# A chunked RWKV-7 scan on one core: another order of evictions, sigmoids and branch-A products

## What was changed

Two products of each branch-A block move: k = 0, 1 of block i now stand in step i behind the next C, ahead of SU, and k = 2, 3 in step i + 1 ahead of U. So the branch begins in step 0 (with its wait on `w2_in`), and two products are left behind the loop where there were four. In step 6 the first two stand behind Y; in step 7 they are those of block 7, in bank 5. ScalarE copies y ahead of the second turns, and makes the sigmoids of steps 1 and 2 between the evictions of W and U. VectorE gates block i - 1 in step i behind B instead of at the start of step i + 1.

```diff
--- before.py
+++ after.py
@@ -1020,10 +1020,8 @@
                     transposed(0, 1)
                 if not last:
                     Bq(i + 1)
-                if i == 1:
-                    pe.wait_ge(sem("w2_in"), 16)
                 if i:
-                    for k in range(2):
+                    for k in range(2, 4):
                         att_branch(7, i - 1, k)
                 U(i, 1)
                 U(i, 0)
@@ -1031,12 +1029,19 @@
                     C_with_turns(i + 1)
                 if i > 5:
                     gn_transposed(i - 2)
-                if i:
-                    for k in range(2, 4):
-                        att_branch(7, i - 1, k)
+                if i == 0:
+                    pe.wait_ge(sem("w2_in"), 16)
+                if last:
+                    pe.wait_ge(sem("B_out"), after(i, 1))
+                if i != STEPS - 2:
+                    for k in range(2):
+                        att_branch(5 if last else 7, i, k)
                 if not last:
                     SU(i)
                 Y(i)
+                if i == STEPS - 2:
+                    for k in range(2):
+                        att_branch(7, i, k)
                 if i < STEPS - 2:
                     transposed(i + 1, 1)
 
@@ -1058,7 +1063,7 @@
                                      start=(k == 0 and e == 0), stop=(k == 3 and e == 1))
                 return ins
 
-            for k in range(4):
+            for k in range(2, 4):
                 att_branch(5, 7, k)
             gn_transposed(6)
             pe.wait_ge(sem("Y_out"), STEPS)
@@ -1474,6 +1479,9 @@
                 for d in (1, 0):
                     if i:
                         moved_one(Wt, "W", 2 * i + 2 - d, 2, 0, d)
+                if i in (1, 2):
+                    act.wait_ge(sem("gates_in"), 16)
+                    gate_sigmoid(0, i - 1)
                 for d in (1, 0):
                     moved_one(Ut, "U", 2 * i + 2 - d, 2, 0, d)
                 if i == 0:
@@ -1483,15 +1491,12 @@
                 if i > 4:
                     gn_square(i - 1)
                     gn_root(i - 1)
-                if i < STEPS - 2:
-                    T_out(i + 1, 1)
                 if i < STEPS // 2:
                     act.wait_ge(sem("Y_mm"), i + 1)
                     fn(yv[:, i:8 - i:7 - 2 * i], by(psum[:, 1024:2048], 2)[:, :, 256:512].rearrange("p d (m v) -> p d m v", m=PAIRS),
                        ACT.Copy).then_inc(sem("Y_out"), 1)
-                if i in (1, 2):
-                    act.wait_ge(sem("gates_in"), 16)
-                    gate_sigmoid(0, i - 1)
+                if i < STEPS - 2:
+                    T_out(i + 1, 1)
             gn_square(7)
             gn_root(7)
 
@@ -1890,12 +1895,12 @@
 
             for i in range(STEPS):
                 last = i == STEPS - 1
-                if i > 1:
-                    att_gated(i - 2, 7)
                 if not last:
                     C_out(i + 1, 0)
                     for d in range(DIRS):
                         B_out(i + 1, d)
+                    if i:
+                        att_gated(i - 1, 7)
                 if i > 4:
                     gn_centre(i - 1)
                 if not last:
```

## The program it belongs to

```python
def _wkv7_step(S, inp):
    w, kd, v, nkk, kka, r = inp
    sa = jnp.einsum('dbhvk,dbhk->dbhv', S, nkk)
    S = S * w[..., None, :] + sa[..., None] * kka[..., None, :] + v[..., None] * kd[..., None, :]
    y = jnp.einsum('dbhvk,dbhk->dbhv', S, r)
    return S, y
...
att = windowed_attention(q, k, v, attn_sink[l]) @ w_br_attn[l]
rw = rwkv7_bidir(feat, ...) @ w_br_rwkv[l]
g_att, g_rw = jnp.split(jax.nn.sigmoid(gl), N_BRANCH, axis=-1)
mixed = (g_att * att + g_rw * rw) @ w_out[l]
...
moe = expert_choice_moe(h, router_w[l], w_gate, w_up, w_down)   # the second half, after the scan
```

## The kernel as it stood

| what | us |
|---|---|
| time, median of 3 runs (lowest, highest) | 1536.81 (1536.27, 1539.05) |
| the profiled execution: its own time / its span | 1536.35 / 1534.6 |
| TensorE busy (share of the span) | 1393.4 (91%) |
| ScalarE / VectorE busy | 218.2 / 449.5 |
| scan, step 0 to the last y | about 376.3 to 485.5 |
| one ScalarE sigmoid of 128x2048 (and its table load) | 1.91 (1.28) |
| one copy of y on ScalarE / one eviction of turns | 0.59 / 0.60 |
| two of branch A's products in a full-clock step | 1.91 |
| `w_br_attn` load, issue to landing | 8.0 |
| VectorE's last scaling of the group norm ends / TensorE's outer products of branch B begin | 499.62 / 500.29 |

### Profiler output for the unedited kernel

The page is one execution under the profiler, slowest core; times in us unless marked ns, Lnnn a source line. Parts: engine busy times, 40 slices in busy tenths (PEclk is TensorE's granted clock), DMA queues, the critical chain, the costliest instruction groups (busy, mean ns, idle before and its releaser), DMA issues.

```text
span 1534.6 us, 21666 instructions
## 1 busy us (share of the span) xinstructions
PE 1393.4 (91%) x9315; PEld 656.5 (43%) x9315; DVE 449.5 (29%) x813; ACT 218.2 (14%) x444; POOL 39.1 (3%) x45
## 2 busy tenths in 40 slices
PE   4999999999799995999999799899899989889888
PEld 1444544446676553453353253253253343243332
DVE  2799654842246415102102102102101101101102
ACT  2035003332232011110010010010010010010002
POOL 2001230000000000000000000000000000000000
PEclk9999999999999996999999999999999999999999
DMA  9953142272205438999999999999999999999996
GB/s 346 360 198 110 56 110 83 83 191 80 104 4 205 145 162 340 391 388 430 428 427 428 428 428 429 430 427 429 429 429 428 429 429 427 429 429 429 428 426 252
DMA packets 92279, 483.49 MB, mean 315 GB/s; under 512 B 36187, under 2 KB 53677, under 8 KB 62517
## 3 DMA queue, kind: packets, MB, share of 16 engines
q1 hardware_dynamic: 92157, 482.49, 77.6%
q10 hardware_dynamic: 56, 0.01, 0.0%
HBM read 470.93 MB, written 10.50 MB: 314 GB/s over the span
## 4 chain that ended last, share of the span: by engine, by line
PE 67%; DMA 26%; DVE 2%; issue 2%; ACT 1%; POOL 1%; SPq 1%; DVEq 0%; POOLq 0%; ACTq 0%
PE psum L1186 16%; DMA arena<-in_exp_w_up_dram 14%; DMA arena<-in_exp_w_gate_dram 11%; PE psum L606 10%; PE psum L1203 10%; PE psum L694 7%; PE psum L1153 4%; PE psum L1085 4%; PE psum L1008 2%; PE psum L1294 2%; DMA arena<-in_ada_w_dram 1%; PE psum L1223 1%; PE psum L818 1%; PE psum L741 1%; PE psum L773 1%
## 5 line engine op out<-in xcount | busy, mean ns | idle before, releaser
L1186 PE MATMUL psum<-arena 128*64 128x512 f32 x2048 | 472.3, 618 | 72.3 <-DMA arena<-in_exp_w_up_dram 55.4
L1186 PEld LDWEIGHTS psum<-arena 128*64 128x64 f32 x2048 | 163.8, 142 | 373.1 <-issue 372.5
L1203 PE MATMUL psum<-arena 128*64 128x512 f32 x960 | 208.9, 593 | 7.1 <-issue 5.4
L606 PE MATMUL psum<-arena 128*128 128x512 f32 x336 | 147.5, 599 | 1.4 <-DVE arena L1640 1.4
L1203 PEld LDWEIGHTS psum<-arena 128*64 128x64 f32 x960 | 80.8, 137 | 129.6 <-issue 129.4
L694 PE MATMUL psum<-arena 128*128 128x512 f32 x256 | 122.0, 610 | 0.0
L606 PEld LDWEIGHTS psum<-arena 128*128 128x128 f32 x336 | 63.8, 192 | 82.3 <-issue 79.7
L2017 DVE TENSOR_TENSOR arena<-arena,psum 128x512 f32<-128x512 f32 x32 | 19.8, 681 | 261.1 <-PE psum L1186 261.1
L2031 DVE TENSOR_TENSOR arena<-psum,arena 128x1024 f32<-128x1024 f32 x7 | 8.6, 1224 | 251.9 <-PE psum L1203 251.9
L1542 ACT ACTIVATE arena<-psum,arena 128x128 f32<-128x128 f32 x64 | 24.3, 457 | 327.3 <-PE psum L1153 327.3
L2009 DVE TENSOR_TENSOR arena<-arena,psum 128x512 f32<-128x512 f32 x32 | 19.8, 681 | 168.2 <-ACT arena L1551 168.2
(11 more groups left out here) (282 smaller groups left out, 1101.1 us busy)
## 6 DMA issues: line engine op xcount, KB each, us to landing
arena<-in_exp_w_gate_dram SPq DMA_DIRECT2D x64, 2048.0 KB, 23.8
arena<-in_exp_w_up_dram SPq DMA_DIRECT2D x60, 2048.0 KB, 26.1
arena<-in_exp_w_down_dram SPq DMA_DIRECT2D x58, 2048.0 KB, 26.9
arena<-in_ada_w_dram SPq DMA_DIRECT2D x24, 1024.0 KB, 10.0
arena<-in_w_in_dram SPq DMA_DIRECT2D x16, 1024.0 KB, 5.8
arena<-in_exp_w_down_dram SPq DMA_DIRECT2D x12, 1024.0 KB, 24.9
arena<-in_exp_w_up_dram SPq DMA_DIRECT2D x8, 1024.0 KB, 8.3
arena<-in_x_dram SPq DMA_DIRECT2D x2, 2048.0 KB, 8.6
```

Source lines behind the costliest of these rows:

```text
L606: ins = mm(bank(b % 4), by(w_ring[g % 2], KC)[:, k, j * P:(j + 1) * P], by(hT, KC)[:, k, :], start=(k == 0), stop=(k == KC - 1))
L1186: ins = mm(bank(4 * kind + n)[e * 64:(e + 1) * 64, :], by(xeT, KC)[:, k, e * 64:(e + 1) * 64], by(home(j + e, first), 2)[:, r, n * 512:(n ...
L1203: ins = mm(bank(4 + n)[e * 64:(e + 1) * 64, :], by(hidT, FBLK)[:, 4 * kk + b, e * 64:(e + 1) * 64], by(ring[(j + e) % RING], 4)[:, b, n * ...
```

## Expected

The prediction took TensorE to bound the scan. Its terms, -4.8 - 1.3 - 2.4 + 1.9 - 0.7 = -7.3 us, with everything later moving along, gave 1529.5 us, range 1525.5 to 1533.8.

## On the chip

The edit hardly moved the run time (-0.44%).

The changed kernel takes 1530.45 us (median of 9 runs, 1527.53 to 1534.74); the kernel before took 1536.81 us in 9 runs beside them. The ratio is 0.9956 with a 95% interval of 0.9942 to 0.9970: 0.44% faster; the medians lie 6.36 us apart. The profiled execution took 1527.53 us and is the fastest of the nine; its span is 1525.8 us. Of its lead, 1.3 us had come up before the scan began, so in what follows the scan is measured from its own start.

A forecast was written before the change was run, and what follows sets the result against it.

The forecast's parts named there:

- The gap of 1.2 us goes at the ends of steps 0 to 3: Ends of scan steps 0 to 3: with y copied under the turns, TensorE's wait of about 1.2 us goes, 4.8 us.
- The sigmoid out of the way: End of step 1: the first sigmoid no longer holds back the gating that branch A's next block awaits, 1.3 us less.
- Step 7, 1.4 us of waits and 1.0 us of low clock: Step 7: products behind Y of step 6 and earlier gating fill 1.4 us and spare 1.0 us of low clock.
- Step 0 costs 1.9 us: Step 0: branch A's wait for weights falls mostly under the standing 3.51 us gap; only two products charged, 1.9 us more.
- Behind the loop 0.7 us come back: Behind the loop: removing two products returns only 0.7 us, as VectorE's group norm ends 0.7 us before TensorE's outer products.

## Review

### Why the prediction was right in its sum and wrong in one step

The forecast was 1529.5 us, made of -7.3 us; measured were 1530.45 us against 1536.81, so -6.36 us between the medians, and -7.45 us in the two traces between the start of the scan and the mixing of the two branches. Here W, U, SU and Y are TensorE's products of a step, in this order, SU makes the state's update and Y the output, and "the state of step 1" is the moment at which VectorE finishes that update.

The main cause stands: TensorE bounds the scan, and the change fills or takes away its waits between steps. Two of its parts were undone one at a time. With the turns (transposes for the next step) evicted ahead of y again the kernel took 1533.99 us and lost 3.55 us in the trace; with the first products of branch A's block 6 ahead of SU instead of behind Y it took 1532.84 us and lost 4.03 us. The third part is the end of step 1: even with the turns first again, the stretch from the state of step 1 to that of step 2 fell from 14.97 to 13.10 us. No run moved the sigmoid and the gating back by themselves; that they are the cause is read from the 1.81 us that TensorE waited there for the gating before, and no longer does. Up to the state of step 1, 1.98 us were lost: 3.55 + 4.03 + 1.87 - 1.98 = 7.47 us. That this meets 7.45 so closely is partly chance: the trace with block 6's products ahead of SU was already 0.56 us later at the state of step 5, ahead of the change made in it.

- *The gap of 1.2 us goes at the ends of steps 0 to 3, 4.8 us.* Right for the three steps 1 to 3, which gave 1.38, 1.22 and 1.40 us when the exchange alone was undone, and wrong for step 0. **This is the step that failed.** At the end of step 0 another wait stood close behind the eviction: TensorE reached W of step 1 earlier and stood still there, for 0.92 us in the changed kernel and for 3.96 us with the exchange made alone in the kernel before, at places where the program awaits no other engine. In the latter the loss in step 0 and at the sigmoid ate everything, and the time didn't move (ratio 1.0000, 0.9986 to 1.0014).
- *The sigmoid out of the way, 1.3 us.* Measured 1.87 us (14.97 to 13.10). The forecast took a step of 12.30 us, 12.04 of them busy, as step 4 and as the measure of a step without the gap; in the trace this is step 5, and step 4 took 13.10 us, gap included. That leaves the argument as it is, since VectorE adds y ahead of step 5.
- *Step 7, 1.4 us of waits and 1.0 us of low clock.* Measured 3.33 us, under-sized by 0.9 us. I had given a share to the gating done earlier; with the group of two products put back ahead of SU the stretch from step 5's state to Y of step 7 took 28.90 us against 28.77 before, so on balance the group's place carries all of it. The earlier gating did remove a wait of 0.46 us, but then the stop in W of step 7 grew from 1.86 to 2.66 us. The group behind Y covers VectorE's eviction of y and the stop is 1.66 us, and the products behind it keep the full clock: two products took 3.51 us at a granted clock of 0.53 with the group ahead, 1.91 us with it behind. The Trainium skill, "Advanced Engine Details and Errata", Clock Domains, has TensorE's array go down to 1.2 GHz when idle; the 0.53 of 2.4 GHz agrees.
- *Step 0 costs 1.9 us, since the wait for the weights falls under a stop that is there anyway.* The stop inside Y of step 0 did vanish: 3.51 us before, none after. But the weights landed after 9.1 us, not 8.0, the products took 3.63 us at half clock, and step 1's state came 1.98 us later. Set against the 1.2 us that the end of step 0 was to give back, the stretch is 1.3 us worse than forecast. Starting the branch in step 1 instead didn't avoid it: step 1's state then came another 1.25 us later, and the time was the same (1530.97 us).
- *Behind the loop 0.7 us come back of the two products removed.* Measured 0.17 us: TensorE now waits 1.5 us for VectorE's group norm ahead of its first products of branch B, where it had waited for nothing. The forecast had looked for this wait at branch B's later products.

So the sum came out near by luck: misses of +1.3 us in step 0 and +0.5 us behind the loop were set off by 0.9 us in step 7 and about 1.0 us that the stretch from the state of step 1 to that of step 5 gave beyond the forecast.

What these stops are can be read from the traces in large part. The eight traces have 18 stops of 0.8 us or more at places where the program awaits no other engine. Each stands behind TensorE's matmul number 2368, 2495, 2622, 2749 or 4784 of 9315, the first four 127 apart; the one behind number 2495 stands at the same count in kernels that have other matmuls ahead of it, and the one behind number 4784, in step 7, is in all eight. Each ends 1.2 to 1.5 us after the end of a packet of 16 KB on an instruction queue. For the stop of 0.92 us in the changed kernel, which ended at 395.05, this packet ran from 392.61 to 393.67; the view of the DMA queues for 392.6 to 393.7 has it:

```profile
q8 instruction: 1, 0.02, 6.0%
```

Ahead of the 18 stops two such packets start 6.0 to 8.8 us apart, and data moves at 236 to 385 GB/s in between (in two of them TensorE's own wait for branch A's weights lies there as well); in steps 2 to 5 of the changed kernel, with 4 GB/s, they start 3.4 to 4.7 us apart. So TensorE most likely waits there for its next instructions. That loads delay them is shown for W of step 1: with y copied ahead of the turns in the kernel before, holding back 3 MB of loads took the stop of 3.96 us away, the packets there came 3.5 us apart instead of 6.6, and another stop of 1.99 us appeared where the held loads then ran. It is not shown for Y of step 0: 2.96 of 3.44 us stayed, with the load of branch A's weights still running there, which no run took away. No run moved the packets by themselves.

### What to carry to other kernels

An eviction that the next stage waits for goes ahead of one that has slack, and work for the bounding engine goes where that engine would wait for another's eviction: here the two are worth about 3.6 and 4.0 us of 7.45. Such gains belong to the order as a whole: the same exchange that is worth 3.6 us in the changed kernel was worth nothing alone, because the engine only arrived earlier at the next stop and left it at a lower clock (0.52 of full speed). Before counting a gap as gain, ask what the engine meets right behind it, and at which clock.

### What the runs showed of the hardware

TensorE stopped for 0.8 to 4.0 us inside runs of small products where the program awaits no other engine, 18 times in eight traces, always at the same few counts of matmuls, and went on 1.2 to 1.5 us after a 16 KB packet on an instruction queue had ended. After such a stop the same two products took up to 3.71 us instead of 1.91. The load of branch A's weights, 2 MB, took 7.8 to 9.2 us from issue to landing in the eight traces, and 9.1 us both with 3 MB of other loads issued right behind it and with none.
